# Hybrid attention layer on eight cores: 40 of 56 feature-major projection jobs moved into the stage of global attention

## The chip, the cores and the metric

The kernel runs on the 8 cores of one Trainium2 chip. Each core works on one of the 8 batch elements (2048 tokens of 1024 numbers); the weights are the same for all, and no core sends anything to another. The metric is the device time in microseconds (us) of the slowest core, the median of several executions. The profile is of one execution, on its slowest core.

## The reference, cut to what matters

```python
h = rms_norm(x, g_pre) * (1 + scale) + shift            # adaLN, from c
qa, ka, va, ga, qb, kb, vb, gb = split(h @ w_in)
qa, ka = rope(rms_norm(qa)), rope(rms_norm(ka))          # 8 query heads, 2 key heads, 64 wide
oa = global_attention(qa, ka, va) * silu(ga)             # softmax over all 2048 tokens
ob = window_attention(qb, kb, vb, rel, sink) * silu(gb)  # +-128 tokens, 8 heads on 2
y = concat(oa, ob) @ w_out
x = x + gate * rms_norm(y, g_post)
```

## The kernel before, in words

Every engine runs its own list of instructions in the order in which the Python code adds them (`P.add`, `P.dma`); waits between engines are derived from what an instruction reads and writes. SBUF is one array, `big`, cut into regions by hand; PSUM is 8 banks of 128 x 512 f32.

Stage 1 (to about 100 us) loads x, normalises and transposes it into `hT` (feature-major, bf16), and computes the modulation from `w_ada`.

Stage 2 is the input projection. It has 16 steps, one for each block of 128 tokens. `tok_mm` (L636, 16 matmuls) computes q, k and v of the next block token by token; `tok_post` normalises and rotates q and k of this block on ACT (L645 to L665) and DVE (L661 to L702); then come 4 (steps 0 to 7) or 3 (steps 8 to 15) *feature-major jobs*, and `tok_tr` transposes the rotated q and k (L717) and copies them out of PSUM (ACT L719). After step 1 stands `gate_part` (L478 to L561), and in steps 0 to 7 a bias table is built (L438, L442). On each engine the order is that of the code, so ACT's L719 of a step stands behind the gates of that step's jobs, and `tok_post` of the next step stands behind L719.

A feature-major job is (m, nt): 8 matmuls of 128 x 128 weights by 512 tokens (L605) into a bank of 4, 5, 6, for 14 column blocks m and 4 token blocks nt. m = 0 to 3 and 10 to 13 are gates (for global and for window attention): ACT computes exp(-g), ln(1 + .), exp(-.) (L612, L614, L616), and DVE multiplies by g (L618). m = 4 to 7 is the query of window attention (copied by DVE L621), m = 8, 9 its key (ACT L624). The weights of a block m are loaded by a DMA on POOL's queue into one of four buffers `wbuf`; when stage 2 is over, `w_out` (2 MB in bf16) is loaded on the same queue, over the weights of stage 2.

Stage 3 is global attention: 4 pairs of heads x 4 blocks of 512 queries x 16 blocks of 128 keys = 256 iterations, 16 to a group. An iteration has two score matmuls (`a_qk`, L773 and L775, 64 rows of the array each, side by side), one exponential of two banks on ACT (`a_exp`, L781), and four matmuls (`a_pv`, L791 to L797, 64 columns of the array each, in two pairs): value x p for both heads, and ones x p, whose rows all hold the row sum. Each group accumulates into two banks, which alternate with two others from group to group, and a bank holds the values of one head and the row sums of the other. `a_post` then takes two reciprocals of 64 rows on DVE (L816, L817), multiplies by the gate and by the values, and writes over the gate.

The order in an iteration is written out: `a_exp(i)`, `a_qk(i + 2)`, `a_pv(i)`. Stage 4 is window attention (L881 to L956), stage 5 the output projection, norm and residual (L981 to L999).

Of the kernel before, what the change touches and what calls it, by code (L numbers as in the profile page):

```python
# [15 lines left out]
KC = 8  # L16
# [198 lines left out]
def build_program(stop=None):  # L215
# [29 lines left out]
    with contextlib.ExitStack() as stack:  # L245
# [50 lines left out]
        o_W = region(5632)  # L296
# [22 lines left out]
        wbuf = [bf16v(o_W + 3584 + i * 512, 512).rearrange("p (k n) -> p k n", k=8) for i in range(4)]  # L319
# [47 lines left out]
        P.add("dve", lambda e: e.memset(ones_bf, 1.0), writes=["ones_bf"])  # L367
# [4 lines left out]
        o_rows = o_QB  # L372
# [218 lines left out]
        feat_jobs = [(m, nt) for m in range(14) for nt in range(4)]  # L591
        feat_state = {"i": 0}

        def emit_feat_job(banks=(4, 5, 6)):
            i = feat_state["i"]
            if i >= len(feat_jobs):
                return
            feat_state["i"] += 1
            m, nt = feat_jobs[i]
            wi = m % 4  # L600
            if nt == 0:
                P.dma("pool", ("wbuf", wi), wbuf[wi], win_v[:, :, 896 + m * 128:896 + (m + 1) * 128], writes=[("wbuf", wi)])
            fb = banks[i % len(banks)]
            for kc in range(KC):
                P.add("pe", lambda e, kc=kc, wi=wi, nt=nt, fb=fb: e.matmul(bank(fb), wbuf[wi][:, kc, :], hT[:, kc, nt * 512:(nt + 1) * 512],  # L605
                                                                            start=(kc == 0), stop=(kc == KC - 1)),
                      reads=[("wbuf", wi)] + HTM, writes=[("ps", fb)])
            tsl = slice(nt * 512, (nt + 1) * 512)
            if m < 4 or m >= 10:
                gch = m if m < 4 else m - 6  # L610
                etmp = f32v(o_hT_tmp + (i % 2) * 512, 512)
                P.add("act", lambda e, fb=fb, etmp=etmp: e.activation(out=etmp, in_=bank(fb), func=AF.Exp, scale=-1.0),  # L612
                      reads=[("ps", fb)], writes=[("etmp", i % 2)])
                P.add("act", lambda e, etmp=etmp: e.activation(out=etmp, in_=etmp, func=AF.Ln, scale=1.0, bias=1.0),  # L614
                      reads=[("etmp", i % 2)], writes=[("etmp", i % 2)])
                P.add("act", lambda e, etmp=etmp: e.activation(out=etmp, in_=etmp, func=AF.Exp, scale=-1.0),  # L616
                      reads=[("etmp", i % 2)], writes=[("etmp", i % 2)])
                P.add("dve", lambda e, fb=fb, etmp=etmp, gch=gch, tsl=tsl: e.tensor_tensor(out=GT[:, gch, tsl], in0=bank(fb), in1=etmp, op=ALU.mult),  # L618
                      reads=[("ps", fb), ("etmp", i % 2)], writes=[("GT", gch, nt)])
            elif m < 8:  # L620
                P.add("dve", lambda e, fb=fb, m=m, tsl=tsl: e.tensor_copy(out=QB[:, m - 4, tsl], in_=bank(fb)),  # L621
                      reads=[("ps", fb)], writes=[("QB", m - 4, nt)])
            else:
                P.add("act", lambda e, fb=fb, m=m, tsl=tsl: e.activation(out=KB[:, m - 8, tsl], in_=bank(fb), func=AF.Copy),  # L624
                      reads=[("ps", fb)], writes=[("KB", m - 8, nt)])

        o_hT_tmp = o_E
# [112 lines left out]
        while feat_state["i"] < len(feat_jobs) and KNOBS.get('p2_feat', True) and (not MERGE or stop == 2):  # L740
            emit_feat_job()
# [14 lines left out]
        o_A = (o_T + 1024) if MERGE else o_hT  # L756
        PT = [bf16v(o_A + i * 512, 512).rearrange("p (u q) -> p u q", u=2) for i in range(3)]
        Rt = f32v(o_A + 1536, 512)
        Tt = f32v(o_A + 2048, 512)
        OBs = [f32v(o_A + 2560 + i * 512, 512) for i in range(2)]  # L760
        wout_v = wout_d.rearrange("(kc p) n -> p kc n", p=128)
        if not MERGE:
            P.dma("pool", "wout", Wout, wout_v, writes=["Wout"], extra=[ph2_last_pe])
        itersA = [(hp, qc, kb) for hp in range(4) for qc in range(4) for kb in range(NT)]

# [12 lines left out]
        def a_exp(i):  # L778
            sL, sU = (0, 1) if i % 2 == 0 else (2, 3)
            pi = i % 3  # L780
            P.add("act", lambda e: e.activation(out=PT[pi], in_=psum[:, sL:sL + 2, :], func=AF.Exp),  # L781
                  reads=[("ps", sL), ("ps", sU)], writes=[("PT", pi)])

        def a_pv(i):
            hp, qc, kb = itersA[i]
            kv = hp // 2
            g = i // NT
            OB1, OB2 = (4, 5) if (g % 2 == 0 or MERGE) else (6, 7)
            pi = i % 3
# [311 lines left out]
```

How the kernel before makes its waits and increments, by code:

```python
    def emit(self, eng_name, eng, final_waits=()):  # L154
        waited = {}
        for op in self.ops[eng_name]:
            for d, kinds in op.deps.items():
                if not self._needs_wait(d, kinds, eng_name):
                    continue
                if d.kind == "dma":
                    sem, val = d.sem, d.sem_val
                else:
                    sem, val = self.eng_sem[d.eng], d.inc_val
                if waited.get(sem.num, 0) >= val:
                    continue
                eng.wait_ge(sem, val)
                waited[sem.num] = val
            ins = op.fn(eng)
            if op.kind == "dma":
                ins.then_inc(op.sem, 16)
            elif op.inc_needed:
                ins.then_inc(self.eng_sem[eng_name], 1)
        for sem, val in final_waits:
            eng.wait_ge(sem, val)
```

## Time and profile before

| | us |
|---|---|
| median of 3 runs | 726.16 |
| the 3 runs | 726.16, 722.1, 758.9 |
| span of the profiled execution, slowest core | 719.8 |
| spans of the 8 cores | 712.0 to 719.8 |
| PE busy, DVE busy, ACT busy | 573.9, 424.4, 474.2 |

The span goes from the first to the last instruction of the core; the time has the start and end of the program in addition. PE is TensorE (PEld its weight loads, which may run beside a matmul), ACT ScalarE, DVE VectorE, POOL GpSimd, SP the engine that issues most of the DMAs. A matmul's duration in a row reaches to where its result has left the array, so consecutive matmuls overlap; the distance between two starts is what a matmul takes of PE. "128*64" in a matmul's row is the part of the array that its weights use (rows * columns).

### The profile page before, as it was taken

The numbers are of one execution on the slowest core, as the hardware profiler recorded it, in microseconds if no ns is written. First come the engines' busy times: TensorE is split into PE (matmuls) and PEld (weight loads), VectorE is DVE, ScalarE is ACT, GpSimd is POOL, SyncE is SP. The second block draws the span as 40 slices with busy tenths as digits, with TensorE's granted clock in tenths as the row PEclk, the third lists the DMA queues.
The fourth block names the chain that finished last, engine by engine and source line by source line (L and its number), as shares of the span: only waits on it lengthen the run. The fifth ranks groups of instructions, "written<-read, shape, count | busy, mean of one in ns | idle before, by whom it ended". The sixth has DMA issues, their size and how long they took to land.

```text
span 719.8 us, 13079 instructions; the slowest of 8 cores (712.0 to 719.8 us)
## 1 busy us (share of the span) xinstructions
PE 573.9 (80%) x3504; PEld 226.7 (31%) x3504; DVE 424.4 (59%) x534; ACT 474.2 (66%) x734; POOL 68.3 (9%) x60
## 2 busy tenths in 40 slices
PE   0223467887999988699999999999975877777995
PEld 0223123333444444122222222222222333332442
DVE  1223725545675556345566546664568999993775
ACT  3540237255314688899999999999974766762443
POOL 3000200000000000000000000000012344340000
PEclk9999989789999999799999999999995555657998
DMA  8999982122321300450000000000000000000886
GB/s 177 242 245 169 158 88 27 26 27 26 38 30 15 30 1 2 70 136 1 1 1 1 2 1 1 2 2 1 1 1 1 2 1 2 1 0 26 295 296 232
DMA packets 33342, 42.88 MB, mean 60 GB/s; under 512 B 16324, under 2 KB 25796, under 8 KB 33270
## 3 DMA queue, kind: packets, MB, share of 16 engines
q0 software_dynamic: 24064, 13.93, 15.7%
q1 hardware_dynamic: 9206, 28.12, 12.2%
q8 instruction: 30, 0.49, 0.3%
q14 instruction: 42, 0.34, 0.2%
HBM read 47.56 MB, written 8.40 MB: 78 GB/s over the span
## 4 chain that ended last, share of the span: by engine, by line
PE 68%; DMA 11%; DVE 11%; ACT 4%; issue 3%; another core or an unknown queue 1%; POOL 0%; DVEq 0%; ACTq 0%; POOLq 0%
PE psum L773 12%; PE psum L605 12%; PE psum L791 12%; PE psum L981 8%; PE psum L795 8%; DMA big<-w_ada 7%; DVE big L899 7%; PE psum L636 6%; DMA big<-w_in 4%; PE psum L929 3%; PE psum L935 2%; PE psum L438 1%; ACT big L614 1%; ACT big L612 1%
## 5 line engine op out<-in xcount | busy, mean ns | idle before, releaser
L781 ACT ACTIVATE big<-psum 128x1024 bf16<-128x1024 f32 x256 | 235.2, 1154 | 1.1 <-PE psum L775 1.0
L816 DVE RECIPROCAL big<-psum 64x512 f32<-64x512 f32 x16 | 53.6, 3350 | 101.1 <-PE psum L797 101.1
L605 PE MATMUL psum<-big 128*128 128x512 bf16 x448 | 101.5, 385 | 5.6 <-DMA big<-w_in 5.6
L791 PE MATMUL psum<-big 128*64 128x512 bf16 x256 | 103.8, 405 | 0.3 <-ACT big L781 0.3
L793 PE MATMUL psum<-big 128*64 128x512 bf16 x256 | 103.8, 406 | 0.0
L775 PE MATMUL psum<-big 64*128 64x512 bf16 x256 | 99.9, 391 | 0.0
L773 PE MATMUL psum<-big 64*128 64x512 bf16 x256 | 96.4, 377 | 2.4 <-ACT big L781 2.4
L797 PE MATMUL psum<-big 128*64 128x512 bf16 x256 | 97.5, 381 | 0.0
L795 PE MATMUL psum<-big 128*64 128x512 bf16 x256 | 97.5, 381 | 0.0
L899 POOL TENSOR_TENSOR big<-big 128x512 bf16<-128x512 f32 x32 | 46.5, 1474 | 301.3 <-ACT big L894 252.1
L894 ACT ACTIVATE big<-psum 128x1024 f32<-128x1024 f32 x48 | 47.4, 1022 | 38.2 <-DVE big L899 31.3
L899 DVE TENSOR_TENSOR big<-big 128x512 bf16<-128x512 f32 x64 | 63.4, 1046 | 2.5 <-ACT big L894 1.7
L636 PE MATMUL psum<-big 128*128 128x512 bf16 (+1 forms) x256 | 57.7, 385 | 8.1 <-DVE big L582 8.1
L605 PEld LDWEIGHTS psum<-big 128*128 128x128 bf16 x448 | 44.2, 99 | 58.7 <-issue 8.9
L981 PE MATMUL psum<-big 128*128 128x512 bf16 x256 | 58.2, 389 | 4.9 <-DVE big L956 4.9
L773 PEld LDWEIGHTS psum<-big 64*128 64x128 bf16 x256 | 23.7, 93 | 111.8 <-issue 111.8
L929 PE MATMUL psum<-big 128*64 128x256 bf16 x92 | 36.3, 394 | 24.5 <-DVE big L899 24.0
L817 DVE RECIPROCAL big<-psum 64x512 f32<-64x512 f32 x16 | 53.8, 3361 | 0.5
L618 DVE TENSOR_TENSOR big<-psum,big 128x512 bf16<-128x512 f32 x32 | 21.6, 689 | 42.8 <-ACT big L616 42.8
L791 PEld LDWEIGHTS psum<-big 128*64 128x64 bf16 x256 | 27.2, 106 | 59.3 <-issue 59.3
L471 PE MATMUL psum<-big 128*128 128x1 bf16 x128 | 4.0, 165 | 51.8 <-DMA big<-w_ada 51.8
L985 ACT ACTIVATE big<-psum 128x1024 bf16<-128x1024 f32 x16 | 16.4, 1023 | 35.4 <-PE psum L981 35.4
(114 smaller groups left out, 949.2 us busy)
## 6 DMA issues: line engine op xcount, KB each, us to landing
big<-x SPq DMA_DIRECT2D x32, 512.0 KB, 8.8
out<-big SPq DMA_DIRECT2D x16, 512.0 KB, 3.6
big<-w_ada POOLq DMA_DIRECT2D x6, 1024.0 KB, 34.9
big<-w_in POOLq DMA_DIRECT2D x14, 256.0 KB, 4.6
big<-w_out POOLq DMA_DIRECT2D x1, 2048.0 KB, 20.5
big<-scr SPq DMA_DIRECT2D x8, 192.5 KB, 3.4
big<-w_in POOLq DMA_DIRECT2D x1, 1024.0 KB, 70.4
big<-w_in POOLq DMA_DIRECT2D x1, 768.0 KB, 76.5
```

The costliest lines, as they stand in the source:

```text
L605: P.add("pe", lambda e, kc=kc, wi=wi, nt=nt, fb=fb: e.matmul(bank(fb), wbuf[wi][:, kc, :], hT[:, kc, nt * 512:(nt + 1) * 512], start=(kc = ...
L636: P.add("pe", lambda e, kc=kc, n=n, bb=bb, ncols=ncols, tsl=tsl: e.matmul(bank(bb)[:, 0:ncols], hT[:, kc, tsl], Wtok[:, kc, n * 512:n * 51 ...
L773: P.add("pe", lambda e: e.matmul(bank(sL), QKA[0:64, 4 + kv, ksl], QKA[0:64, hp, qsl], start=True, stop=True), reads=rd, writes=[("ps", sL)])
L775: P.add("pe", lambda e: e.matmul(bank(sU), QKA[64:128, 4 + kv, ksl], QKA[64:128, hp, qsl], start=True, stop=True), reads=rd, writes=[("ps" ...
L781: P.add("act", lambda e: e.activation(out=PT[pi], in_=psum[:, sL:sL + 2, :], func=AF.Exp), reads=[("ps", sL), ("ps", sU)], writes=[("PT", ...
L791: P.add("pe", lambda e: e.matmul(bank(OB1, slice(0, 64)), VA[:, kb, kv, :], PT[pi][:, 0, :], start=st, stop=sp_), reads=[("VA", kb), ("PT" ...
L793: P.add("pe", lambda e: e.matmul(bank(OB1, slice(64, 128)), ones_bf, PT[pi][:, 1, :], start=st, stop=sp_), reads=["ones_bf", ("PT", pi)], ...
L795: P.add("pe", lambda e: e.matmul(bank(OB2, slice(0, 64)), ones_bf, PT[pi][:, 0, :], start=st, stop=sp_), reads=["ones_bf", ("PT", pi)], wr ...
L797: P.add("pe", lambda e: e.matmul(bank(OB2, slice(64, 128)), VA[:, kb, kv, :], PT[pi][:, 1, :], start=st, stop=sp_), reads=[("VA", kb), ("P ...
L899: P.add(eng, lambda e, u=u, et_ap=et_ap: e.tensor_tensor(out=v4(PTB[slot][:, u, :]), in0=v4(etmpB[ei][:, u, :]), in1=et_ap, op=ALU.mult), ...
L929: P.add("pe", lambda e, blk=blk, kb=kb, ptl=ptl, first=first, last=last: e.matmul(bsl(bank(OB1, slice(0, 64)), blk), VB[:, kb, kv, :], ptl ...
L981: P.add("pe", lambda e, ch=ch, n=n, bb=bb: e.matmul(bank(bb), GT[:, ch, tsl], Wout[:, ch, n * 512:(n + 1) * 512], start=(ch == 0), stop=(c ...
```

## The change

16 jobs (m = 4 to 7) stay in stage 2, one to a step. The other 40, all gates among them, become a stream of 320 single matmuls: after each exponential of stage 3 as many are added as the table `FILL` gives for that step of the group (20 to a group of 16 steps, none in steps 3 and 4). The order in an iteration is now `a_exp(i)`, then `a_pv` of an earlier iteration, the matmuls of the stream, `a_qk(i + 2)`. A group's `a_pv` begins in step 3 (two in steps 3 and 4, one in the others), and the last one runs in step 0 of the next group. All values go into bank 4 and all row sums into bank 5; `a_post` copies both out first and takes one reciprocal. The jobs use banks 6 and 7. The gate is one tanh: with ones of 2.0 in place of 1.0, g (1 + tanh(g / 2)) over twice the row sum is the same as silu(g) over the row sum. A block's weights are asked for at the block's first matmul or, from a stream that has come that far, after job nt = 1 of the block before it in its lane (gates of global attention are one lane, the rest the other). The load of `w_out` stays where it was in the code, ahead of the new stream.

```diff
-        o_W = region(5632)
+        o_W = region(6144)
...
-        wbuf = [bf16v(o_W + 3584 + i * 512, 512)...
+        wbuf = [bf16v(o_W + 4096 + i * 512, 512)...
...
-        P.add("dve", lambda e: e.memset(ones_bf, 1.0), writes=["ones_bf"])
+        P.add("dve", lambda e: e.memset(ones_bf, 2.0), writes=["ones_bf"])
...
+        def weights_of(m):
+            lane = "a" if m < 4 else "b"
+            if m not in loaded:
+                wi = (0 if lane == "a" else 2) + lane_next[lane] % 2
+                lane_next[lane] += 1
+                P.dma("pool", ("wbuf", wi), wbuf[wi], win_v[...], writes=[("wbuf", wi)])
+                loaded[m] = wi
+            return loaded[m]
+
+        def feat_job(m, nt, banks):
...
             for kc in range(KC):
-                P.add("pe", lambda e, kc=kc, wi=wi, nt=nt, fb=fb: e.matmul(...
+                P.add("pe", lambda e, kc=kc: e.matmul(bank(fb), wbuf[wi][:, kc, :], hT[:, kc, tsl], start=(kc == 0), stop=(kc == KC - 1)),
                       reads=[("wbuf", wi)] + HTM, writes=[("ps", fb)])
+                if kc < KC - 1:
+                    yield
             if m < 4 or m >= 10:
...
-                P.add("act", ... AF.Exp, scale=-1.0) ... AF.Ln, scale=1.0, bias=1.0) ... AF.Exp, scale=-1.0)
-                P.add("dve", ... e.tensor_tensor(out=GT[:, gch, tsl], in0=bank(fb), in1=etmp, op=ALU.mult),
+                P.add("act", lambda e: e.activation(out=etmp, in_=bank(fb), func=AF.Tanh, scale=0.5),
+                P.add("dve", lambda e: e.scalar_tensor_tensor(out=GT[:, gch, tsl], in0=etmp, scalar=1.0, in1=bank(fb), op0=ALU.add, op1=ALU.mult),
...
+        early = stream(PLAIN[:16], (4, 5, 6))
         tok_mm(0)
-        for tb in range(n_tb):
+        for tb in range(NT):
...
             tok_post(tb)
-            njobs = 1 if MERGE else (4 if tb < 8 else 3)
-            for _ in range(njobs if KNOBS.get('p2_feat', True) else 0):
-                emit_feat_job()
+            for _ in range(KC):
+                next(early, None)
             tok_tr(tb)
...
+        PT = [bf16v(o_T + i * 512, 512)... for i in range(6)]
...
+        P.dma("pool", "wout", Wout, wout_v, writes=["Wout"], extra=[ph2_last_pe])
...
+            for dst, lhs, key in ((OB, VA[:, kb, kv, :], ("VA", kb)), (SB, ones_bf, "ones_bf")):
+                for u, sl in ((0, lo), (1, hi)):
+                    P.add("pe", ... e.matmul(bank(dst, sl), lhs, pt[:, u, :], start=st, stop=sp_),
...
+            P.add("dve", lambda e: e.tensor_copy(out=Oc, in_=bank(OB)), ...
+            P.add("dve", lambda e: e.tensor_copy(out=Sc, in_=bank(SB)), ...
+            P.add("dve", lambda e: e.reciprocal(out=Rt, in_=Sc), ...
+            P.add("dve", ... out=Tt, in0=Rt, in1=GT[:, hp, qsl] ...
+            P.add("dve", ... out=GT[:, hp, qsl], in0=Oc, in1=Tt ...
...
+        FILL = [1, 3, 3, 0, 0, 1, 1, 1, 1, 2, 1, 1, 2, 1, 1, 1]
+        rest = PLAIN[16:] + GATE_B
+        order = []
+        for g in range(16):
+            order.append(GATE_A[g])
+            order.extend(rest[g * len(rest) // 16:(g + 1) * len(rest) // 16])
+        fill = stream(order, (6, 7))
...
         for i in range(nA):
+            s = i % NT
             a_exp(i)
-            if i + 2 < nA:
-                a_qk(i + 2)
-            a_pv(i)
-            if itersA[i][2] == NT - 1:
-                a_post(i)
+            n_pv = 0
+            if s == 0:
+                n_pv = 1 if i else 0
+            else:
+                n_pv = min(2 if s < 6 else 1, i - pv_next[0]) if s >= 3 else 0
+            for _ in range(n_pv):
+                do_pv()
+            for _ in range(FILL[s]):
+                next(fill, None)
+            if i + 2 < nA:
+                a_qk(i + 2)
```

The first exponentials of stage 4 now wait for the last instructions of stage 3 (`phA_all`), and so do the loads of x for stage 5; the key blocks m = 8, 9 are copied by DVE instead of ACT; the rows for the gate of the residual are kept in another region.

## Rows read from the trace of the kernel before

**Rows 1.** The page's chain that ended last, by engine.
```profile
PE 68%; DMA 11%; DVE 11%; ACT 4%; issue 3%; another core or an unknown queue 1%; POOL 0%; DVEq 0%; ACTq 0%; POOLq 0%
```

**Rows 2.** Windows: us, busy PE, PEld, DVE, ACT, POOL (count), granted clock, DMA share, GB/s.
```profile
180.00:254.00 74.00, 70.68 (x365) 34.43 (x362) 44.39 (x104) 30.95 (x80) 5.24 (x6) 1.00 0.24 28
254.00:297.60 43.60, 33.71 (x178) 15.87 (x178) 27.54 (x61) 35.56 (x77) 0.87 (x1) 0.94 0.00 1
297.60:534.40 236.80, 235.37 (x1532) 67.88 (x1532) 131.89 (x76) 235.13 (x257) 0.00 (x0) 0.99 0.08 17
```

**Rows 3.** Groups by line and form: count | busy us, mean ns | idle before, releaser.
```profile
L781 ACT ACTIVATE big<-psum 128x1024 bf16<-128x1024 f32 x256 | 235.2, 1154 | 1.1 <-PE psum L775 1.0
...
L612 ACT ACTIVATE big<-psum 128x512 f32<-128x512 f32 x32 | 18.7, 585 | 25.6 <-PE psum L605 20.7 <-PE psum L717 4.2 <-DVE big L618 0.6
...
L378 ACT ACT_TABLE_LOAD x1 | 1.3, 1283 | 2.8 <-DMA big<-cT 2.8
```

**Rows 4.** Timeline of PE in stage 3: start, duration in us, line, weights, shape.
```profile
303.42 0.40 PE L791 MATMUL psum<-big 128*64 128x512 bf16 x1
...
303.66 0.38 PE L795 MATMUL psum<-big 128*64 128x512 bf16 x1
...
303.98 0.39 PE L773 MATMUL psum<-big 64*128 64x512 bf16 x1
...
304.30 0.40 PE L791 MATMUL psum<-big 128*64 128x512 bf16 x1
```

**Rows 5.** Timeline of PE in stage 4, at the lower clock.
```profile
602.15 0.42 PE L932 MATMUL psum<-big 128*64 128x256 bf16 x1
602.36 0.42 PE L935 MATMUL psum<-big 128*64 128x256 bf16 x1
...
602.71 0.39 PE L881 MATMUL psum<-big 64*128 64x256 bf16 x1
```

**Rows 6.** Timelines of PE and of PEld at the end of stage 2.
```profile
294.53 0.80 PE L717 MATMUL psum<-big 128*128 128x128 bf16 x6 [4.20 <-ACT big L616]
...
295.26 0.10 PEld L773 LDWEIGHTS psum<-big 64*128 64x128 bf16 x1 [0.20 <-issue]
```

**Rows 7.** Timeline of ACT and DVE in a step of stage 2 without gates.
```profile
228.09 0.81 ACT L719 ACTIVATE big<-psum 128x768 bf16<-128x768 bf16 x1
...
230.19 0.82 DVE L661 TENSOR_REDUCE big<-big 128x10 f32<-128x640 f32 x1 [5.04 <-ACT big L652]
...
234.47 0.49 DVE L702 TENSOR_TENSOR big<-big 128x128 bf16<-128x128 f32 x2
```

**Rows 8.** Timeline of ACT and DVE in steps 1 and 2, `gate_part` between.
```profile
112.37 0.79 ACT L719 ACTIVATE big<-psum 128x768 bf16<-128x768 bf16 x1
...
115.39 0.81 DVE L661 TENSOR_REDUCE big<-big 128x10 f32<-128x640 f32 x1
...
126.87 0.79 ACT L719 ACTIVATE big<-psum 128x768 bf16<-128x768 bf16 x1
...
139.03 0.81 DVE L661 TENSOR_REDUCE big<-big 128x10 f32<-128x640 f32 x1
```

**Rows 9.** Timelines of PE and POOL: the first job, and the issue of its weights.
```profile
72.84 3.88 POOL L120 DMA_DIRECT2D big<-w_in  x4
...
100.43 9.22 PE L605 MATMUL psum<-big 128*128 128x512 bf16 x32 [5.59 <-DMA big<-w_in]
```

**Rows 10.** The chain in order of time, a step with three plain jobs: start, us.
```profile
230.86 5.18 PE psum L605 x24
```

**Rows 11.** DMA issues: KB each, median us from issue to landing.
```profile
big<-w_in POOLq DMA_DIRECT2D x14, 256.0 KB, 4.6
big<-w_out POOLq DMA_DIRECT2D x1, 2048.0 KB, 20.5
```

**Rows 12.** Timeline of DVE between stages 3 and 4.
```profile
534.70 3.35 DVE L816 RECIPROCAL big<-psum 64x512 f32<-64x512 f32 x1 [5.26 <-PE psum L797]
...
543.06 0.69 DVE L822 TENSOR_TENSOR big<-psum,big 64x512 bf16<-64x512 f32 x1
```

More of the change, by code:

```diff
@@ L589, in build_program @@
         t2_guard = [ph05_last_dve, ph05_last_pe, P.last["act"]] + guard_ops
[L591 to L601, printed above, removed]
-                P.dma("pool", ("wbuf", wi), wbuf[wi], win_v[:, :, 896 + m * 128:896 + (m + 1) * 128], writes=[("wbuf", wi)])
-            fb = banks[i % len(banks)]
+        GATE_A = [(m, nt) for m in range(4) for nt in range(4)]
@@ L604, in emit_feat_job @@
+        def feat_job(m, nt, banks):
+            fb = banks[job_no[0] % len(banks)]
+            ei = job_no[0] % 2
+            job_no[0] += 1
+            wi = weights_of(m)
+            tsl = slice(nt * 512, (nt + 1) * 512)
             for kc in range(KC):
-                P.add("pe", lambda e, kc=kc, wi=wi, nt=nt, fb=fb: e.matmul(bank(fb), wbuf[wi][:, kc, :], hT[:, kc, nt * 512:(nt + 1) * 512],
-                                                                            start=(kc == 0), stop=(kc == KC - 1)),
+                P.add("pe", lambda e, kc=kc: e.matmul(bank(fb), wbuf[wi][:, kc, :], hT[:, kc, tsl], start=(kc == 0), stop=(kc == KC - 1)),
@@ L607, in emit_feat_job @@
                       reads=[("wbuf", wi)] + HTM, writes=[("ps", fb)])
-            tsl = slice(nt * 512, (nt + 1) * 512)
+                if kc < KC - 1:
+                    yield
             if m < 4 or m >= 10:
                 gch = m if m < 4 else m - 6
[L611 to L619, printed above, removed]
+                etmp = f32v(o_E + ei * 512, 512)
@@ L622, in emit_feat_job, with stream @@
                       reads=[("ps", fb)], writes=[("QB", m - 4, nt)])
             else:
-                P.add("act", lambda e, fb=fb, m=m, tsl=tsl: e.activation(out=KB[:, m - 8, tsl], in_=bank(fb), func=AF.Copy),
+                P.add("dve", lambda e: e.tensor_copy(out=KB[:, m - 8, tsl], in_=bank(fb)),
                       reads=[("ps", fb)], writes=[("KB", m - 8, nt)])
-        o_hT_tmp = o_E
+            yield
+        def stream(jobs, banks):
+            for j, (m, nt) in enumerate(jobs):
+                yield from feat_job(m, nt, banks)
+                if nt == 1:
+                    later = [x for x, _ in jobs[j:] if x != m and (x < 4) == (m < 4)]
+                    if later:
+                        weights_of(later[0])
@@ L822, in a_post @@
-            P.add("dve", lambda e: e.tensor_tensor(out=GT[hi, hp, qsl], in0=s2(hi), in1=Tt[hi, :], op=ALU.mult),
-                  reads=r2 + ["Tt"], writes=[("OG", hp, qc, 1)])
-        nA = len(itersA) if KNOBS.get("p3", True) else 0
-        if nA:
-            a_qk(0)
-            a_qk(1)
-        for i in range(nA):
-            a_exp(i)
+            ex = ph2_all if i < NT else ()
+            P.add("dve", lambda e: e.tensor_copy(out=Oc, in_=bank(OB)), reads=[("ps", OB)], writes=["Oc"], extra=ex)
@@ L834, in build_program @@
-            if itersA[i][2] == NT - 1:
-                a_post(i)
-            if MERGE and i % 6 == 5:
-                emit_feat_job(banks=(6, 7))
-        if MERGE:
-            while feat_state["i"] < len(feat_jobs):
-                emit_feat_job(banks=(6, 7))
-            P.dma("pool", "wout", Wout, wout_v, writes=["Wout"], extra=[P.last["pe"]])
+        while pv_next[0] < nA:
+            do_pv()
+        for _ in fill:
+            pass
+        phA_all = [P.last["pe"], P.last["act"], P.last["dve"]]
@@ L960, in build_program @@
         ytile = [f32v(o_QKA + i * 1024, 1024) for i in range(3)]
[L961 removed]
+        xr = [f32v(o_T + i * 1024, 1024) for i in range(3)]
         junk5 = bf16v(o_T2, 512)
```

99 lines of the change are left out of this document (47 added, 52 removed).

## The prediction, made before the changed kernel ran

> **What bounds the kernel now.** I read the chain that ended last first: 68% of it is PE [rows 1], so I ask of each stage whether PE is really the limit there. The windows by stage tell [rows 2]. From 180 to 254 us PE is busy 70.7 of 74 us at a granted clock of 1.00: stage 2 is bound by its matmuls while the jobs are plain. From 254 to 297.6 us ACT is the busiest (35.6 of 43.6): these are the steps with gates, three activations each. From 297.6 to 534.4 us both PE and ACT show over 99% busy. Which of the two holds stage 3? An exponential takes ACT 235.2 / 256 = 0.919 us [rows 3], and 256 of these are the stage. PE's starts, in a stretch where it ran without waiting, show its own need [rows 4]: scores to first value pair 0.32 (303.98 to 304.30), first to second pair 0.24, second pair to the next scores 0.32, together 0.88. So PE has 0.04 us to spare in an iteration, no more.
>
> But 512 columns at the full clock take 0.213 us (2.4 GHz), so 0.24 of that 0.88 is no streaming. It stands where the cut of the array changes, 64 rows to 64 columns and back: 0.107 us per change. In stage 4, at a clock near 1.2 GHz, 256 columns within one cut take 0.21 (602.15 to 602.36) and the step to another cut 0.35 [rows 5]. From the whole array to 64 rows the one example points the same way: the weights of L773 load at 295.26, not during the transposes before it [rows 6]. So each change of cut that the trace shows has a price, 0.11 us at the full clock.
>
> **Stage 2 after.** It loses 40 jobs. What is late next is the chain through one step: the copy L719 starts at 228.09, L661 2.10 later, the last rotation L702 ends at 234.96 [rows 7], and the transposes with both handovers take another 0.8: 7.7 us. PE needs less: 24 matmuls of at most 512 columns, 5.1 us at the full clock, and the transposes. In steps 0 to 7 the copies of the bias table stand on DVE ahead of L661, which then starts 3.02 us after L719 (112.37 to 115.39) instead of 2.10 [rows 8]: 8.6 us. `gate_part` stays: L719 at 126.87, the next L661 at 139.03, 12.16 instead of 3.02, so 9.1 more, once [rows 8]. The start stays too: the first job waits for its weights until 100.43 [rows 9], which the change doesn't touch (m = 4 is asked for where m = 0 was). One job instead of four then takes about 3 us (a quarter of 9.22, and more at the lower clock), the transposes 0.6. Sum: 100.4 + 3.6 + 8 x 8.6 + 7 x 7.7 + 9.1 = 235.8, against 294.53 + 0.80 = 295.3 now [rows 6]. That saves 59.5; I take 57, since PE will idle 2 us in each step and the granted clock may fall for part of it. Bounds: 62 (no table cost), and 20 if every step ran at 1.2 GHz (24 x 0.43 = 10.3 us).
>
> **Stage 3 after, PE.** 320 matmuls of 0.216 us (24 of L605 in 5.18 [rows 10]) are 69 us of work for an engine that has 0.04 x 256 = 10 to spare. If each change of cut costs 0.107, a group of 16 steps takes: ten steps with one matmul of the stream 0.24 + 3 x 0.32 = 1.20 each; two with two, 1.42 each; steps 1 and 2 with three and no value pairs, 0.32 + 2 x 0.216 + 0.32 = 1.07 each; steps 3 and 4 with two value iterations, 2 x 0.32 + 3 x 0.23 = 1.33 each. That is 12.0 + 2.8 + 2.1 + 2.7 = 19.6, and 314 for 16 groups. Written by the price c of a change: 240 + 704 c (44 changes in a group). Bounds: c = 0 gives 240, and ACT then holds the stage; c = 0.107 gives 314. No row shows a whole-array matmul between tiled ones at the full clock; I take 0.107, the value of the nearest rows [rows 4].
>
> The Trainium skill says it outright, in "TensorEngine Tiling (Array Packing)", section Key Properties: a change of tiling mode, not of tile, drains TensorE. By that rule the stage is 314; by a reading of the rows in which only the pair of 64-row and 64-column cuts pays, it is 288 (below).
>
> **Stage 3 after, ACT.** It gets 32 tanh. The nearest row is L612, the same shape from PSUM: 0.585 us [rows 3]. ACT then has 235 + 19 = 254 us of work, under PE's 314, so the time itself is hidden. The order is not: tanh waits for the last matmul of its job, and the next exponential stands behind it. Within a step the value pairs and the matmul take 0.56, the result 0.39 more, tanh 0.6: the exponential starts at about 1.65 and ends at 2.7, where the scores that reuse its banks are due at 2.08. So up to 0.6 for each gate, 19 in all; nothing, if ACT runs further ahead. I take 0.3 each, 10 us.
>
> One table load stands in the whole trace (1.28 us, with exp and ln in use) [rows 3]; tanh may add one or two, 1 us on the path. "ScalarE: Activation LUTs", section Table sets, of the Trainium skill lists exp with tanh in one set and exp with ln in another; by its price of some 2.66 us for a switch, two would be 5.3, 4 more than I take.
>
> **The weights of the first job.** The stream's first matmul stands in step 0, right after the first exponential, and needs the weights of m = 0. They are asked for behind the load of `w_out` on POOL's queue, and that waits for the end of stage 2. This queue serves in order: the four loads issued from 72.84 on landed only at 100.43 [rows 9], while one alone takes 4.6 [rows 11]. `w_out` takes 20.5, now beside three loads of x, which the change moves to the end of stage 3. Bounds: 4.6, if the small load passes the large one, and 20.5 + 4.6 = 25; two iterations of scores are done meanwhile. I take 19 of pure waiting. Behind that matmul on PE stand all later scores, so ACT stops too. Later weights are asked for two jobs (some 15 us) ahead and are hidden; those of m = 8 follow m = 0 at once.
>
> **What costs nothing.** The one value bank: both copies end about 1.6 us after the last value pair, and steps 1 and 2 keep PE in other work for 2.1 plus the rest of step 0. Of DVE's 131.9 busy us in the stage the reciprocals are most; it gets lighter. Jobs leave their banks on DVE behind at most one `a_post` (some 6 us), and a bank is needed again after a whole job of the other (7 us or more). The loads of x wait on SP with nothing behind them but later outputs, and have stage 4 to land in.
>
> **The tail of stage 3.** Before, 534.70 to 543.75 on DVE [rows 12]; after, two copies, one reciprocal of 3.35 and two products, some 6.5, but then the first window exponential, which was done in that shadow, follows: 1.5 less.
>
> **Sum.** Stage 3 from the last transposes on is now 534.4 - 295.3 = 239; after, 314 + 10 + 1 + 19 = 344, 105 more. 719.8 - 57 + 105 - 1.5 = 766.3 for the span. The median shown is 726.2, 6.4 over the span; I keep that: 772.7, say 773.
>
> **Rivals.** (a) The other side: the stream fills the gaps of 0.24 us instead of adding some. Then PE needs 240, ACT holds the stage with 254, and with 10 + 1 + 19 it is 284: 60 less, 713, within 2%. For: 0.24 of each 0.88 is idle array, and the matmul that follows a scores or value pair depends on neither. Against: the gap stands at the change, whatever comes next [rows 5, 6]. It decides at c: stage 3 is even with before (726) at c = 0.04, and 2% slower from 0.06 on. If the weights also landed early and tanh found ACT ahead, 25 less: 688, faster.
> (b) The stream rides on a change that is paid anyway, so only 28 of the 44 cost: 288, hence 747. Still slower.
> (c) The small load passes the large one: 15 less, 758.
> (d) Tanh and exp sit in different tables, so each gate reloads twice: 32 x 2 x 1.28 = 82 on ACT [rows 3], each time with PE waiting behind the exponentials: near 850. Against: exp and ln of the gates shared one table before.
>
> **How the numbers follow.** My forecast 0.60, with (b) or (c) 0.16 more, (a) 0.18 (0.08 of it with early weights or idle ACT, the faster part), (d) 0.03, and 0.03 for PE's granted clock falling in a stage that is now dense from end to end. Within 2% is about what a measurement of this kernel can tell from no change (711.6 to 740.7). Faster by over 2%: 0.09. Within: 0.13, most of (a) and the best end of (b). Slower: 0.78. The likeliest case alone reaches from 750 (weights early, tanh free) to 797 (25 of waiting, 19 for tanh, stage 2 saving 45). The range is 718 to 800: it takes in (b), (c) and the middle of (a).
>
> **What would show it.** Right: stage 2 ends at 230 to 245 us with steps of 8 us; PE idle for about 19 us at the start of stage 3, released by the DMA of `w_in`; steps of 1.2 us with starts 0.32 apart wherever the cut changes, and ACT idle a quarter of the stage. Wrong: matmuls of the stream 0.22 after a value pair and scores 0.22 after them; ACT busy throughout stage 3; more than three table loads; a stage 2 that still lasts over 160 us.

## The result, and the profile of the kernel after

The changed kernel takes 771.86 us (median of four runs, 771.4 to 772.27), beside 724.6 us (median of four, the lowest 722.1) for the kernel before. Some executions of a kernel are a few per cent longer, with a lower clock on one die; the comparisons below leave these out. So compared, the changed kernel takes 1.0686 times as long, 95% interval 1.0649 to 1.0723. It is slower, as forecast, and the forecast of 773 lies 1 us off.

That the sum came out is partly luck: its terms were off by about 10 us each, in both directions. The same views as before show it. The page:

```profile
span 769.5 us, 11796 instructions; the slowest of 8 cores (763.1 to 769.5 us)
...
PE 584.6 (76%) x3504; PEld 215.4 (28%) x3504; DVE 383.7 (50%) x542; ACT 453.0 (59%) x664; POOL 69.3 (9%) x60
...
PE 55%; DVE 13%; DMA 13%; issue 8%; ACT 8%; another core or an unknown queue 1%; POOL 1%; DVEq 0%; ACTq 0%; POOLq 0%
```

PE has as many matmuls as before, and 11 us more of busy time, in a span that is 49.7 us longer. In the chain its share fell from 68% [rows 1] to 55%; DMA, DVE, "issue" and ACT have it now. So the time did not go into more work. The windows by stage (the columns as in [rows 2]: busy time of PE, PEld, DVE, ACT and POOL, granted clock, DMA share, GB/s) say where it went:

```profile
99.70:226.30 126.60, 94.56 (x486) 45.02 (x488) 87.79 (x211) 45.62 (x135) 1.75 (x2) 0.96 0.12 15
226.30:248.10 21.80, 0.99 (x5) 0.09 (x4) 0.00 (x0) 2.75 (x3) 4.38 (x5) 0.50 0.95 122
248.10:265.50 17.40, 15.53 (x69) 3.81 (x69) 0.69 (x1) 10.78 (x11) 0.00 (x0) 0.74 0.29 29
265.50:583.50 318.00, 302.43 (x1783) 86.24 (x1783) 115.40 (x113) 259.06 (x276) 5.25 (x6) 1.00 0.06 6
```

The first line is stage 2, the next three are stage 3. Stage 2 ends at 226.3 where it ended at 295.3 before. Stage 3 takes 357.2 us (239 before): 21.8 in which PE has 0.99 us of work, 17.4 at a granted clock of 0.74, and 318.0 at the full clock. Stages 4 and 5 take 186.0 (185.6 before).

The wait at the start of stage 3, in the timeline of POOL and of PE (start, duration, instruction; in brackets the idle time before it and what ended it; here and below, lines in between that the reading does not need are left out):

```profile
226.87 0.88 POOL L120 DMA_DIRECT2D big<-w_out  x1 [63.24 <-PE psum L788]
227.73 3.52 POOL L120 DMA_DIRECT2D big<-w_in  x4
```

```profile
226.66 0.63 PE L786 MATMUL psum<-big 64*128 64x512 bf16 x1
...
248.14 0.59 PE L615 MATMUL psum<-big 128*128 128x512 bf16 x1 [20.84 <-DMA big<-w_in]
...
282.00 0.62 PE L803 MATMUL psum<-big 128*64 128x512 bf16 x4
282.56 0.39 PE L615 MATMUL psum<-big 128*128 128x512 bf16 x1
282.88 0.39 PE L786 MATMUL psum<-big 64*128 64x512 bf16 x1
283.20 0.62 PE L803 MATMUL psum<-big 128*64 128x512 bf16 x4
```

The large load goes out first, the four small ones right behind it, and the stream's first matmul (L615) waits 20.84 us for its weights, with all later scores (L786) behind it. The last four lines are one ordinary step: value pairs to stream 0.56 (0.24 between the pairs, then 0.32), stream to scores 0.32, scores to value pairs 0.32, together the 1.20 of the forecast.

What PE waits for from the start of stage 3 to 580 us (us in total, times, longest), and two groups on ACT (busy, mean ns, idle before):

```profile
PE psum L615 <- DMA big<-w_in: 20.8, 1, 20.8
PE psum L786 <- ACT big L793: 17.4, 31, 1.8
```

```profile
L793 ACT ACTIVATE big<-psum 128x1024 bf16<-128x1024 f32 x256 | 255.1, 1028 | 53.6 <-PE psum L788 51.7 <-PE psum L803 0.6
...
L622 ACT ACTIVATE big<-psum 128x512 f32<-128x512 f32 x32 | 19.1, 598 | 29.8 <-PE psum L615 29.7
...
L622 ACT ACT_TABLE_LOAD x1 | 1.3, 1283 | 1.1 <-PE psum L615 1.1
```

PE waits 31 times for an exponential, about once for each of the 32 tanh. ACT, which had no idle time in stage 3 before, now waits over 80 us, nearly all for PE (L788 are scores, L615 the stream). There is one table load for tanh, not one for each gate; a second one stands in stage 4, ahead of its ln.

### The profile page after: what moved, and what is told of

Its sections match the earlier page's. It is cut to its first block, busy times and chain, and to the rows that moved or that the text cites. A ratio compares the mean times of both kernels' runs of the same rounds, so it can differ in the third digit from the quotient of the medians.

```text
span 769.5 us, 11796 instructions; the slowest of 8 cores (763.1 to 769.5 us)
## 1 busy us (share of the span) xinstructions
PE 584.6 (76%) x3504; PEld 215.4 (28%) x3504; DVE 383.7 (50%) x542; ACT 453.0 (59%) x664; POOL 69.3 (9%) x60
## 4 chain that ended last, share of the span: by engine, by line
PE 55%; DVE 13%; DMA 13%; issue 8%; ACT 8%; another core or an unknown queue 1%; POOL 1%; DVEq 0%; ACTq 0%; POOLq 0%
PE psum L803 16%; PE psum L615 11%; PE psum L786 11%; PE psum L996 7%; DMA big<-w_ada 6%; DMA big<-w_in 6%; DVE big L914 5%; ACT big L793 4%; PE psum L944 3%; PE psum L950 2%; DVE big L705 2%; PE psum L731 1%; DVE big L716 1%; PE psum L896 1%
## 5 line engine op out<-in xcount | busy, mean ns | idle before, releaser
L793 ACT ACTIVATE big<-psum 128x1024 bf16<-128x1024 f32 x256 | 255.1, 1028 | 53.6 <-PE psum L788 51.7
L615 PE MATMUL psum<-big 128*128 128x512 bf16 x448 | 141.8, 393 | 27.0 <-DMA big<-w_in 27.0
L803 PE MATMUL psum<-big 128*64 128x512 bf16 x1024 | 154.2, 392 | 0.0
L786 PE MATMUL psum<-big 64*128 64x512 bf16 x256 | 99.8, 391 | 17.4 <-ACT big L793 17.4
L788 PE MATMUL psum<-big 64*128 64x512 bf16 x256 | 100.2, 392 | 0.0
L624 DVE SCALAR_TENSOR_TENSOR big<-big,psum 128x512 bf16<-128x512 f32 x32 | 22.0, 686 | 153.7 <-ACT big L622 153.7
L615 PEld LDWEIGHTS psum<-big 128*128 128x128 bf16 x448 | 38.5, 98 | 133.4 <-issue 117.4
L996 PE MATMUL psum<-big 128*128 128x512 bf16 x256 | 58.4, 389 | 4.8 <-DVE big L971 4.6
L733 ACT ACTIVATE big<-psum 128x768 bf16<-128x768 bf16 x16 | 13.0, 812 | 73.2 <-PE psum L731 73.2
L803 PEld LDWEIGHTS psum<-big 128*64 128x64 bf16 x1024 | 38.9, 108 | 58.0 <-issue 51.5
L812 DVE RECIPROCAL big<-big 128x512 f32<-128x512 f32 x16 | 53.7, 3353 | 2.4 <-DVE big L811 0.9
L944 PE MATMUL psum<-big 128*64 128x256 bf16 x92 | 36.2, 395 | 22.2 <-DVE big L914 19.6
L786 PEld LDWEIGHTS psum<-big 64*128 64x128 bf16 x256 | 23.7, 93 | 96.4 <-issue 96.4
L120 POOL DMA_DIRECT2D big<-w_in x16 | 14.4, 911 | 328.0 <-PE psum L788 191.9
L947 PE MATMUL psum<-big 128*64 128x256 bf16 x92 | 37.3, 407 | 0.0
L950 PE MATMUL psum<-big 128*64 128x256 bf16 x92 | 37.3, 406 | 0.0
L1000 ACT ACTIVATE big<-psum 128x1024 bf16<-128x1024 f32 x16 | 16.4, 1025 | 35.3 <-PE psum L996 35.3
```

What stands on the lines that cost most here:

```text
L615: P.add("pe", lambda e, kc=kc: e.matmul(bank(fb), wbuf[wi][:, kc, :], hT[:, kc, tsl], start=(kc == 0), stop=(kc == KC - 1)), reads=[("wbuf ...
L786: P.add("pe", lambda e: e.matmul(bank(sL), QKA[0:64, 4 + kv, ksl], QKA[0:64, hp, qsl], start=True, stop=True), reads=rd, writes=[("ps", sL)])
L788: P.add("pe", lambda e: e.matmul(bank(sU), QKA[64:128, 4 + kv, ksl], QKA[64:128, hp, qsl], start=True, stop=True), reads=rd, writes=[("ps" ...
L793: P.add("act", lambda e: e.activation(out=PT[i % NPT], in_=psum[:, sL:sL + 2, :], func=AF.Exp), reads=[("ps", sL), ("ps", sL + 1)], writes ...
L803: P.add("pe", lambda e, dst=dst, lhs=lhs, u=u, sl=sl: e.matmul(bank(dst, sl), lhs, pt[:, u, :], start=st, stop=sp_), reads=[key, ("PT", i ...
L812: P.add("dve", lambda e: e.reciprocal(out=Rt, in_=Sc), reads=["Sc"], writes=["RtL", "RtU"], extra=ex)
```

## Experiments

Stage times are read from each trace: stage 2 from the first job to the last transposes, stage 3 from there to the start of the last value pair. The runs come from three chips, on which the kernel before took 717.7 to 723.4 us. A difference of up to 6 us between two times is therefore no evidence; the stage times and waits carry the verdicts.

**The changed kernel again**, for the spread.

> The changed kernel itself, as a yardstick on the chip of these runs: 765 to 773. Its stage 2 is 126 to 128 us long and its stage 3 355 to 358, whatever the chip.

769.66 us (767.85 and 771.47). Stage 2 took 127.7 us, stage 3 353.9 (355 to 358 were expected), the time to the stream's first matmul 21.8, the waits of PE for exponentials 17.3: a stage repeats to 1 to 3 us. The 3.3 us less in stage 3 go with the clock. In the changed kernel PE waits 1.84 us at the first tanh, which has a table load (1.28 us) ahead of it, and the granted clock is 0.50 again from 261 to 263 us. In the repeat PE waits 1.83 us at the same place, and the clock stays at 1.00. No run shows what decides between the two.

**Weights first.** Only the order of two requests on POOL's queue changes.

```diff
+        weights_of(0)
+        weights_of(8)
         P.dma("pool", "wout", Wout, wout_v, ...)
```

> The weights of m = 0 and m = 8 are asked for ahead of w_out; all else as in the changed kernel (771.9 us). Theory (the stream's first matmul waits behind w_out): the 21.8 us at the start of stage 3 go, and with them part of the 17.4 us at a granted clock of 0.74 that follow, so 742 to 751. Rival (the wait only moves, since w_out, x or a later block of weights is then late, or the clock is low for another reason): 764 to 772.

750.73 us (749.02 to 754.82). The stream's first matmul starts 0.57 us after the second scores, without a wait, and stage 3 takes 337.1, 20.1 less. Timeline and window:

```profile
225.78 0.63 PE L788 MATMUL psum<-big 64*128 64x512 bf16 x1
226.35 0.61 PE L615 MATMUL psum<-big 128*128 128x512 bf16 x1
```

```profile
225.40:245.00 19.60, 17.05 (x78) 4.14 (x77) 0.69 (x1) 13.63 (x15) 2.63 (x3) 0.72 0.94 132
```

PE works 17.05 of these 19.6 us, where it had stood, so the wait was the queue's order and nothing else. One detail failed: no part of the low clock went with it (0.72 in this window). The clock is at 0.50 before the stream begins, after PE has idled for 5.48 us ahead of the last transposes.

**The stream in 64 columns.** This tests the price of a change of the array's cut, which is the part of the array that a matmul's weights use: all of it, 64 rows or 64 columns. Each stream matmul becomes two of 64 columns, the cut of the value pairs that stand ahead of it. One change fewer in each step that has both: 32 in a group of 16 steps instead of 44.

```diff
+                for c0 in (0, 64):
...
-   e.matmul(bank(fb), wbuf[wi][:, kc, :], hT[:, kc, tsl], ...)
+   e.matmul(bank(fb, slice(c0, c0 + 64)), wbuf[wi][:, kc, c0:c0 + 64], hT[:, kc, tsl], ...)
```

> In stage 3 each matmul of the stream is issued as two of 64 columns side by side, the cut that the value pairs use; same sums, twice the instructions. Theory (a change of cut costs 0.107 us, whatever it is to): 12 of the 44 changes of a group go, 20 us in all, less 0.01 to 0.03 for each of 320 pairs, so 754 to 760, with no gap between value pairs and stream but the two others unchanged. Rival (the stream pays only its streaming, and the gaps belong to the pairs of 64 rows and 64 columns): nothing to win, and the pairs cost 3 to 10 more, so 773 to 782.

752.99 us (750.95 to 754.6); stage 3 takes 337.1, 20.1 less (16.8 less than in the repeat). One step:

```profile
400.65 0.62 PE L806 MATMUL psum<-big 128*64 128x512 bf16 x4
401.11 0.38 PE L617 MATMUL psum<-big 128*64 128x512 bf16 x2
401.42 0.39 PE L789 MATMUL psum<-big 64*128 64x512 bf16 x1
401.74 0.62 PE L806 MATMUL psum<-big 128*64 128x512 bf16 x4
```

Two value pairs and then the stream: 0.46 instead of 0.56. At the two changes that are left the starts are still 0.31 and 0.32 apart, and the step is 1.09 long. The stream has twice the instructions and is faster. So a change of cut has a price beside the stream's matmuls too, and the rival by which there was nothing to win is dead.

**The stream between the pairs.** The opposite dose: the step's stream matmuls go between the value pair and the ones pair, which adds a change to twelve steps of a group (56). `fills` adds the step's matmuls of the stream; `do_pv(fills)` calls it between the two pairs.

```diff
-            for _ in range(n_pv):
-                do_pv()
-            for _ in range(FILL[s]):
-                next(fill, None)
...
+            if n_pv == 1:
+                do_pv(fills)
...
```

> The changed kernel with the stream's matmuls of a step put between its two value pairs instead of behind them: the same matmuls, but 12 changes of cut more in a group (56, after 44, and 32 with the stream in 64 columns). Theory (0.107 us for a change, less the 0.03 by which two pairs in a row are slower than streaming): 12 x 16 x 0.08 = 15 us more, 781 to 790. Rival (the price is one of each matmul of the stream, wherever it stands): 767 to 774.

780.47 us (779.49 to 782.42), 1.0721 of the kernel before (1.0596 to 1.0847). One step:

```profile
407.30 0.39 PE L786 MATMUL psum<-big 64*128 64x512 bf16 x1
407.62 0.41 PE L805 MATMUL psum<-big 128*64 128x512 bf16 x2
407.96 0.39 PE L615 MATMUL psum<-big 128*128 128x512 bf16 x1
408.28 0.41 PE L805 MATMUL psum<-big 128*64 128x512 bf16 x2
408.62 0.39 PE L786 MATMUL psum<-big 64*128 64x512 bf16 x1
```

Four changes in 1.32 us where three stood in 1.20. All the starts lie 0.32 to 0.34 apart. Stage 3 takes 368.2, 11.0 more: the waits for exponentials shrink from 17.4 us to 6.8 behind the slower steps and hide part of the price.

**The gate after the next exponential.** Tanh and its product are held back until the next exponential has been issued.

```diff
             a_exp(i)
+            while pending:
+                pending.pop(0)()        # tanh and product of a finished job
```

> In stage 3 the tanh of a finished job and its product are put behind the next exponential in the order of ACT and DVE, one step later; all else as in the changed kernel. Theory (tanh makes the next exponential late, 0.5 us for each of 32 gates): the 17.4 us for which the score matmuls wait for ACT mostly go, so 755 to 761. Rival (tanh is hidden, and the waits come from the exponentials themselves or from the bunches of value pairs in steps 3 and 4): 768 to 772.

748.89 us (747.59 to 751.41), 6 us better than expected; stage 3 takes 335.8. The group of the first scores (L792 here, with its idle time at the end), and a window:

```profile
L792 PE MATMUL psum<-big 64*128 64x512 bf16 x256 | 99.7, 390 | 1.2 <-ACT big L799 1.2
```

```profile
400.00:500.00 100.00, 100.00 (x595) 28.34 (x591) 38.40 (x38) 88.29 (x95) 1.75 (x2) 1.00 0.06 6
```

The same window of the changed kernel:

```profile
400.00:500.00 100.00, 94.69 (x561) 26.89 (x557) 33.99 (x35) 80.76 (x88) 1.75 (x2) 1.00 0.09 9
```

The waits fall from 17.4 us to 1.2, and PE is busy throughout. Stage 3 loses 21.4 us (18.1 against the repeat), of which 16.2 are these waits. Some 3 more are the second fall of the clock, which is missing here as in the repeat.

**Two bunches.** The stream in bunches, nearly all in two steps of a group: 34 changes.

```diff
-        FILL = [1, 3, 3, 0, 0, 1, 1, 1, 1, 2, 1, 1, 2, 1, 1, 1]
+        FILL = [0, 1, 1, 0, 0, 0, 0, 9, 0, 0, 0, 0, 9, 0, 0, 0]
```

> The same 20 matmuls of the stream in each group, but 9 each in steps 7 and 12 and one each in steps 1 and 2, so 34 changes of cut in a group and not 44. Theory (the price hangs on the number of changes): 17 us less of PE in the stage, of which ACT, which gets no scores for about 1 us in each bunch, may eat some: 754 to 764. Rival (the price hangs on the number of matmuls, or PE isn't the limit): 770 to 785.

750.99 us (750.79 to 752.81); stage 3 takes 340.0, 17.2 less. It is 3 us better than expected, and 13.9 less than in the repeat's stage 3. ACT idles through a bunch and must catch up after it; that shows as waits of PE for exponentials, 16.2 us in all, no more than in the changed kernel.

**These runs together.** Take from stage 3 the time before the stream's first matmul and all waits for ACT. What is left should be 314 + 16 (n - 44) x 0.107, with n changes in a group; n = 44 is the forecast's 314. The clock falls a second time, early in the stream, in the three runs marked with a star.

| kernel | n | stage 3 | less both waits | by 0.107 |
|---|---|---|---|---|
| 64 columns | 32 | 337.1 | 296.2 | 293 |
| two bunches | 34 | 340.0 | 302.1 | 297 |
| gate later | 44 | 335.8 | 313.9 | 314 |
| changed, again | 44 | 353.9 | 314.8 | 314 |
| weights first* | 44 | 337.1 | 318.2 | 314 |
| changed* | 44 | 357.2 | 318.0 | 314 |
| between pairs* | 56 | 368.2 | 341.0 | 335 |

Like is compared with like: from 32 to 44 changes, without the second fall, one costs (314.8 - 296.2) / 192 = 0.097 us; from 44 to 56, with it, (341.0 - 318.0) / 192 = 0.120. The price is thus shown in both directions for the whole array beside 64 columns; for the other two pairs of cuts the starts 0.32 apart show it. The rule of the Trainium skill that the prediction weighed ("TensorEngine Tiling (Array Packing)", section Key Properties: a change of mode, not of tile, drains TensorE) agrees; the trace has a price at each of these changes.

**The old gate in the new place.** Exp, ln and exp instead of one tanh, with ones of 1.0.

```diff
-   activation(out=etmp, in_=bank(fb), func=AF.Tanh, scale=0.5)
-   scalar_tensor_tensor(..., in0=etmp, scalar=1.0, in1=bank(fb), op0=ALU.add, op1=ALU.mult)
+   activation(out=etmp, in_=bank(fb), func=AF.Exp, scale=-1.0)
+   activation(out=etmp, in_=etmp, func=AF.Ln, scale=1.0, bias=1.0)
+   activation(out=etmp, in_=etmp, func=AF.Exp, scale=-1.0)
+   tensor_tensor(..., in0=bank(fb), in1=etmp, op=ALU.mult)
```

> The changed kernel with the old gate in its stream: exp, ln, exp on ACT and a product by the logit on DVE, and ones of 1.0; all else as in the changed kernel. Theory (what ACT does for a gate makes the next exponential late by nearly its whole length, because it waits for the job's last matmul): 1.3 us more for each of 32 gates, less two table loads, so 800 to 815. Rival (ACT has 90 idle us in stage 3 and hides it): 768 to 782.

845.78 us (841.66 to 848.13), 1.1596 of the kernel before (1.1395 to 1.1797). The sign was expected, the size not: stage 3 takes 434.9, 78 more than with tanh. The wait and a window:

```profile
PE psum L790 <- ACT big L797: 61.3, 31, 2.3
```

```profile
400.00:500.00 100.00, 80.83 (x421) 21.22 (x420) 24.81 (x26) 75.03 (x89) 1.75 (x2) 0.90 0.06 6
```

The waits are 61.3 us, 44 more than with tanh, near the theory's 1.3 for each of 32 gates. Less both waits the stage is 434.9 - 20.1 - 61.3 = 353.5, another 35 more than 318. The granted clock accounts for it: 0.86 to 0.90 from 300 to 660 us, where the changed kernel has 1.00; by estimate that is 0.11 x 360 = 40 us at most, as part of it falls into the waits. At the full clock a step still takes 1.20. After some of the waits, 2.0 us on average, the clock falls to its lower level (0.50 from 436 to 439 us, after a wait of 1.78 that ended at 434.15), after others not (1.78, ended at 412.82). After the 0.56 of the changed kernel it stays at 1.00 from 300 to 580 us.

**Tanh alone, in the kernel before.** The gate's one activation, with every job left in stage 2.

```diff
-   Exp(-g); Ln(1 + .); Exp(-.); tensor_tensor (g * .)
+   Tanh(g / 2); scalar_tensor_tensor ((. + 1) * g)
-   memset(ones_bf, 1.0)
+   memset(ones_bf, 2.0)
```

> The kernel before with nothing but its gate changed to one tanh (and ones of 2.0): order, jobs and banks as before. Theory (the gates held ACT in the last part of stage 2, and tanh frees it until PE is the limit): stage 2 of 170 to 178 us in place of 195, stage 3 237 to 241, though tables are reloaded twice in each step with gates, since ln of the norms and tanh alternate there; 697 to 708. Rival (those reloads, 2.6 us a step, stand on the chain through the step and eat the gain): stage 2 over 187, 714 to 724.

696.13, 699.73 and 700.45 us: 0.9596 of the kernel before (0.9429 to 0.9763). The interval is wide, and the stage times say more: stage 2 takes 176.3 instead of 194.9; stage 3 is as it was (238.1). The table loads, in the groups of ACT:

```profile
L612 ACT ACT_TABLE_LOAD x10 | 12.8, 1283 | 14.3 <-PE psum L605 13.1 <-PE psum L713 1.1
...
L659 ACT ACT_TABLE_LOAD x9 | 11.5, 1283 | 14.1 <-DVE big L657 14.1
```

The gates' tanh and the ln of `tok_post`'s norms (L659) take turns, so the table is loaded 19 times, 24.3 us on ACT. They do not eat the gain: the loads mostly find ACT idle (14.3 and 14.1 us of it stand ahead of them), and two activations of each gate are gone. The Trainium skill has it so ("ScalarE: Activation LUTs", section Table sets: exp with tanh in one set, exp with ln in another); the trace agrees. By the Trainium skill's 2.66 us for a switch ("ScalarE: Activation LUTs", section What ACT_TABLE_LOAD costs) 19 loads would by estimate be 51 us of ACT, in a stage that became 18.6 shorter; the rows show 1.283 each.

**All jobs in stage 2, the rest of the change kept.** No stream: the 56 jobs stand in stage 2, with one value and one row-sum bank, late value pairs and tanh.

```diff
-        early = stream(PLAIN[:16], (4, 5, 6))
+        early = stream(PLAIN[:16] + GATE_A + PLAIN[16:] + GATE_B, (4, 5, 6))
...
-            for _ in range(KC):
+            for _ in range(KC * (4 if tb < 8 else 3)):
...
-        FILL = [1, 3, 3, 0, 0, 1, 1, 1, 1, 2, 1, 1, 2, 1, 1, 1]
+        FILL = [0] * 16
+        fill = iter(())
```

> All 56 jobs back in stage 2 (4 to a step, then 3), with one tanh to a gate; the late value pairs, the single value and row-sum bank and the one reciprocal stay, and nothing of the stream is in stage 3. Theory (the loss of the change comes from the stream alone): stage 2 is bound by PE, 165 to 173 us; stage 3 235 to 240, held by ACT; 690 to 703. Rival (the new order of value pairs or the single bank costs stage 3 time of its own): stage 3 over 248, 708 or more.

707.24 and 707.71 us. Stage 2 takes 174.0, stage 3 249.0, which is 10 more than before (238.9). Why, in the timeline of a step with two iterations of value pairs (L808; L791 are scores):

```profile
399.98 1.05 PE L808 MATMUL psum<-big 128*64 128x512 bf16 x8
400.97 0.39 PE L791 MATMUL psum<-big 64*128 64x512 bf16 x1
401.29 1.05 PE L808 MATMUL psum<-big 128*64 128x512 bf16 x8
```

Such a step is 1.31 us long, above the 0.92 of an exponential, so ACT waits for its scores: 32 times, 8.2 us in all, most of the 10 that are lost. ACT holds this stage and cannot make up for that in steps 1 and 2, where PE has no value pairs and waits for it. So the late value pairs that the single bank brings do not come free where no stream fills their gap. The rival that expected this was right, and the theory's time was missed.

**Three mends**: weights first, 64 columns, gate later, in one kernel.

> The three edits of the first experiments in one kernel: weights of m = 0 and 8 ahead of w_out, the stream in pairs of 64 columns, tanh behind the next exponential. Theory (three prices at three places, which add): stage 3 about 297 us in place of 357, PE still its limit (a step with one matmul of the stream 1.09), so 707 to 716. Rival (they overlap, ACT with 254 us of work or DVE takes over): 720 to 735.

714.59 us (709.25 to 715.55). Stage 3 takes 301.4, where 357.2 less 20.1, 16.8 to 20.1 and 16.2 to 21.4 is 296 to 304. So the three costs are separate and add up. In the profiled execution the granted clock is 0.78 over stage 2, and in stage 3 it is 0.81 from 234 to 264 us. By estimate that costs stage 3 some 6 us (0.19 of the 30). Windows:

```profile
245.00:265.00 20.00, 20.00 (x130) 6.00 (x128) 7.31 (x7) 15.74 (x17) 0.00 (x0) 0.81 0.13 13
265.00:528.00 263.00, 263.00 (x1960) 87.02 (x1956) 107.92 (x106) 242.51 (x260) 5.25 (x6) 1.00 0.07 7
```

PE is the bound without a gap, ACT has 20 us to spare, and stage 2 still has PE idle (94.56 of 126.6 us busy in the changed kernel): 20 jobs belong back there.

**36 and 20.** The three mends, and only 20 jobs, all gates, in the stream: 36 stand in stage 2, which has room for them behind its chain of 7.7 us. The weights of the stream's first two blocks are asked for ahead of `w_out`.

```diff
+        early = stream(PLAIN + GATE_B[:12], (4, 5, 6))
...
-            for _ in range(KC):
+            for _ in range(2 * KC if tb < 8 else 5 * KC // 2):
...
-        FILL = [1, 3, 3, 0, 0, 1, 1, 1, 1, 2, 1, 1, 2, 1, 1, 1]
+        FILL = [0, 2, 2, 0, 0, 1, 0, 1, 0, 1, 0, 1, 0, 1, 0, 1]
```

> 36 jobs in stage 2 (two to a step, then five to two steps), the other 20 as the stream, 10 matmuls to a group, with the three mends. Theory (stage 2 has about 2.5 us of PE idle in each step behind the chain through ACT and DVE, and stage 3 has some room where ACT is the limit): stage 2 127 to 135, stage 3 258 to 268, so 676 to 690. Rival (no free room in stage 2, each job costs its 1.73 us there): stage 2 over 155, 700 to 712.

681.99 us (681.46, 681.48 and 682.5), where the kernel before took 718.19 beside it: faster than both kernels. Windows of its stage 2 and of its stage 3 at the full clock:

```profile
95.90:229.30 133.40, 126.96 (x646) 60.42 (x648) 99.19 (x230) 62.84 (x156) 7.87 (x9) 0.97 0.27 28
250.00:494.00 244.00, 242.73 (x1736) 74.68 (x1736) 101.74 (x93) 237.45 (x258) 1.75 (x2) 1.00 0.03 3
```

20 more jobs make stage 2 only 6 us longer than the 127.7 of the repeat on the same chip, at 95% PE, where 20 x 1.73 would be 35. In stage 3 PE and ACT are both near full: 264.9 us in all.

## Why the prediction was right, step by step

In spans: stage 1 -0.7, stage 2 -68.3, stage 3 +118.3, the rest +0.4, together +49.7 (769.5 - 719.8). The forecast had -57, +105 and -1.5, +46.5, and 6.4 around the span. After, the time of the profiled execution (771.4) lies only 1.9 us above its span, and in every run with a list of its cores the time lies 1.5 to 2.1 above the longest of them. Before, the profile thus fits the execution of 722.1 (2.3 above 719.8). The prediction took the 6.4 from the median of all runs, 4 us too much. So an error of -3 in the span and one of +4 beside it cancelled.

**Stage 2: right in its mechanism, under-credited by 11 us.** The chain through the copy, the reduction and the rotations is late next, as said, and a step is 7.7 us. But the 0.9 us for the bias table was wrong. The first line is from the kernel before, the others from a step in the first half of the changed one, in the timelines of PE, ACT and DVE:

```profile
113.40 0.89 PE L438 MATMUL psum<-big 128*128 128x385 f32 x2 [3.42 <-DVE big L618]
...
148.35 0.49 PE L731 MATMUL psum<-big 128*128 128x128 bf16 x6 [1.68 <-DVE big L716]
148.94 0.81 ACT L733 ACTIVATE big<-psum 128x768 bf16<-128x768 bf16 x1 [4.17 <-PE psum L731]
149.84 1.08 DVE L442 COPY big<-psum 128x128 f32<-128x128 f32 x3 [1.14 <-PE psum L438]
151.05 0.82 DVE L675 TENSOR_REDUCE big<-big 128x10 f32<-128x640 f32 x1
156.07 0.49 PE L731 MATMUL psum<-big 128*128 128x128 bf16 x6 [1.59 <-DVE big L716]
```

The table copies (L442) end at 150.92, and the reduction (L675) starts 2.11 us after the copy of the transposes (151.05 - 148.94), just as in a step without a table (2.10 [rows 7]). The 3.02 of [rows 8] were not the copies' own time: before, their matmul (L438) waited 3.42 us for the product of the step's last gate (L618), and the reduction behind them. The step that failed is thus reading a delay in the old queue as a cost that stays (8 x 0.9 = 7.2). The bound of 62 "no table cost" was too low by its own numbers: 59.5 + 7.2 is 67, and 68.3 was measured. `gate_part` was put at 9.1 and took 6.15 (a step of 13.87 instead of 7.72). And 2.5 were held back for PE's idle time and a falling clock; the clock was 0.96.

**Stage 3, PE: right.** 314 by the price of 0.107, 318 by the trace less its waits, and the two experiments on the dose exclude a price of zero. The range's ends for it (240 and 314) were as far apart as the two signs of the result, and the nearest rows [rows 4, 5] had decided for the right one. The last 4 fit the second fall of the clock: in the repeat, where it does not come, 314.8 are left, and 313.9 with the gate held back. A low clock at the start of the stage was in its 239 us of before already.

**Stage 3, tanh: the right place, too small.** 10 us were taken between 0 and 19; it is 17.4, 0.56 at each of 31 gates. ACT never got ahead: with PE as the bound each exponential is needed as soon as it ends, so the upper bound was the estimate to take. Holding tanh back for one exponential took 16.2 of it away.

**The first weights: right.** 19 taken, 20.84 measured, and asking for them first takes it away whole. Rival (c), by which the small load passes the large one, is dead. Rival (a) would have had ACT as the bound; ACT idles 80 us in stage 3. Rival (b) would have had the stream ride on changes already paid; the step of 1.20, with three changes each at its price, excludes it. Rival (d) saw the alternation, but in the wrong stage: 3 loads here, and 21 in the run with all jobs in stage 2.

**The tail** came as forecast (8.8 us to stage 4's first product instead of 10.3), but stage 4 gave it back: from that product to its last matmul it takes 105.8 us instead of 103.6. A table load (1.28) before its own ln stands there; the sum had 1 us for two loads. That it is the load is not shown, as no run takes it away alone.

**The marks** named for a right forecast stand: steps of 8 us or less in stage 2, PE released by the DMA of `w_in`, starts 0.32 apart at each change, three table loads, ACT idle for 83 of 357 us. Only the end of stage 2, at 226.3, lies outside its 230 to 245.

So the change loses in one place what it gains in another. It saves 68 us in stage 2 by moving 40 jobs out, of which the last kernel shows that 20 could have stayed for some 6 us. And 18.6 of the 68 could be had without moving a job, by tanh alone (194.9 to 176.3). In stage 3 they cost 118: 69 for their matmuls' own time, less what PE had to spare, some 20 for a third change of cut in twelve steps of each group, 17 for tanh ahead of an exponential, and 21 for one late load.

## What to carry to other kernels

Work is hidden only behind an engine that has idle time, and the array's cut belongs to its price: sort matmuls by cut, or split a whole-array one into the cut of its neighbour, before mixing them. When work is moved, ask of the stage that it leaves what is late next, and leave there all that fits behind that. A stage that starts a stream needs its first operand asked for ahead of any large load on the same queue, and an extra instruction on the engine that feeds the bound goes behind the next one that the bound waits for, not before it.

## What was not expected of the hardware

- Waits of 2.0 us, 31 of them, cost more than themselves: the granted clock was 0.86 to 0.90 over 360 us (the old gate in the stream), and 35 us went beside the 61 of waiting. With waits of 0.56 it stayed at 1.00. What decides between the two was not tried.
- The granted clock was at 0.50 at the start of stage 3, or within 2 us of it, in every run, of the kernel before too, after 2.8 to 5.5 us of PE idleness ahead of the last transposes. One wait of 1.84 us at the first tanh brought it to 0.50 again in the changed kernel, and one of 1.83 in the repeat did not.
- In the profiled execution of the three mends the granted clock stood at 0.81, between the two levels, for nearly all of 126 to 264 us. No other profile shows a stretch of that, and all of them have 8 cores at the same dense work.
- Twice as many matmul instructions of half the width took less time than the whole ones (1.09 us for the step instead of 1.20), because they share the cut of their neighbours.
- 19 table loads alternating between tanh and ln left a gain of 4% standing.
